# Small experts multiplied as plain fp32 in column groups, their units mixed between those of the large experts

### What does this kernel compute?

```python
def _moe(h, w_router, b_router, w1, w3, w2):   # h (264, 1024); w1, w3 (8, 1024, 3584); w2 (8, 3584, 1024)
    logits = h @ w_router + b_router
    top_l, top_e = lax.top_k(logits, 2)         # two of eight experts for each token
    gates = jax.nn.softmax(top_l, axis=-1)
    ...
    # every expert e, on the rows xg of the tokens that chose it
        return (jax.nn.silu(xg @ w1[e]) * (xg @ w3[e])) @ w2[e]
    ...
    # the rows go back to their tokens, weighted by the gates
```

### What was edited?

The places become three heavy ones (208, 176 and now 128 rows, all in the big expert's manner) and five small ones (32, 32, 32, 64, 32 rows). The units of the small ones are no longer cast: TensorE multiplies the fp32 weights from the ring, the rows standing still in groups of 32 columns (64 for one place), each group writing its own 32 (64) partitions of one bank. The four parts are then added and turned by a matmul. The 210 small units and the 126 heavy ones form one order: 16 small units, then heavy units with the small ones spread evenly behind them, then the last 8 small ones. A heavy w1 and w3 now share one pair of PSUM banks, and w2 follows one group behind instead of two. The small rows are gathered once for four places. The core of the diff:

```diff
-BIG = (208, 176)
+GATE_AT, GATE_ROWS_AT = 10, 24
+
+
+BIG = (208, 176, 128)
+CAPS = (32, 32, 32, 64, 32)
+PLACES = (None, 4, 5, 3, 6)
+SLOT_ROWS = BIG + (64, 32, 32, 32)
+SLOTS = len(SLOT_ROWS)
 WIDE = max(BIG)
-SLOT_ROWS = BIG + (P,) + 4 * (SMALL,)
-SLOTS = len(SLOT_ROWS)
-SEQUENCE = (("small", 0), ("big", 0), ("small", 1), ("big", 1), ("small", 2), ("large", 0), ("small", 3), ("small", 4))
-FIXED = len(SEQUENCE)
+FIRST_ROWS = CAPS[0]
+SMALL_AT = (0, *(sum(CAPS[1:s]) for s in range(1, len(CAPS))))
+SMALL_ALL = sum(CAPS[1:])
+FIXED = len(BIG) + len(CAPS)
 MAX_LOOPED = 5
-SLOT_OF = {("big", b): b for b in range(len(BIG))}
-SLOT_OF["large", 0] = len(BIG)
-SLOT_OF.update({("small", q): len(BIG) + q for q in range(1, 5)})
 GROUPS = FE // 256
-BEHIND = 2
+BEHIND = 1
...
+SMALL_GROUPS = (("w1", 0), ("w3", 0), ("w1", 1), ("w3", 1), ("w1", 2), ("w3", 2), ("both", 3))
+NG = len(SMALL_GROUPS)
+
+
+def small_units():
+
+
+    units, ends, turns, outs = [], [], [], []
+    for group in range(NG * len(CAPS) + 2):
+        s, g = divmod(group, NG)
+        if s < len(CAPS):
+            kind, p = SMALL_GROUPS[g]
+            if kind == "both":
+                units += [(s, "w1", p, 0), (s, "w1", p, 1), (s, "w3", p, 0), (s, "w3", p, 1)]
+            else:
+                units += [(s, kind, p, i) for i in range(4)]
+            ends.append(len(units) - 1)
+            turns.append(len(units) - 1 + (group >= 2))
+        if group >= 2:
+            s, i = divmod(group - 2, NG)
+            units += [(s, "w2", i // 2, 2 * (i % 2) + part) for part in range(2)]
+            if i == NG - 1:
+                outs.append(len(units) - 1)
+    return units, ends, turns, outs
...
+LEAD_UNITS, LAST_UNITS = 16, 8
+
+
+def merged():
+
+    order = [("small", i) for i in range(LEAD_UNITS)]
+    spread = len(SMALL_UNITS) - LEAD_UNITS - LAST_UNITS
+    i = LEAD_UNITS
+    for h in range(HEAVY):
+        order.append(("heavy", h))
+        while i < LEAD_UNITS + spread * (h + 1) // HEAVY:
+            order.append(("small", i))
+            i += 1
+    return order + [("small", k) for k in range(i, len(SMALL_UNITS))]
+
+
+MERGED = merged()
+UNITS_ALL = len(MERGED)
+SMALL_POS = [MERGED.index(("small", i)) for i in range(len(SMALL_UNITS))]
+HEAVY_POS = [MERGED.index(("heavy", h)) for h in range(HEAVY)]
+CAST_AT = [max(HEAVY_POS[h] - 4, HEAVY_POS[h - WBUF] if h >= WBUF else 0) for h in range(HEAVY)]
+LOWER_AT = [min(CAST_AT[h] + 1, HEAVY_POS[h] - 1) for h in range(HEAVY)]
...
+        small_sums, small_product = banks[:, 2, :], banks[:, 3, :]
...
-                    at = 0 if kind == "w1" else 2
-                    if j:
-                        pe.wait_ge(ev("big_h1_kept" if kind == "w1" else "big_h3_kept"), count)
+                    if kind == "w3":
+                        pe.wait_ge(ev("big_h1_kept"), count + 1)
+                    elif count:
+                        pe.wait_ge(ev("big_h3_kept"), count)
+                    if kind == "w1" and j == 0:
+                        pe.wait_ge(ev("big_x_ready"), 4 * b + 4)
                     hi, lo = (x.rearrange("p (k n) -> p k n", k=KC) for x in (hi, lo))
                     for m in range(2):
                         c = slice(m * P, (m + 1) * P)
                         for k in range(KC):
-                            pe.matmul(banks[:, at + m, 0:2 * width], hi[:, k, c], x_big[b][:, k, :],
+                            pe.matmul(banks[:, m, 0:2 * width], hi[:, k, c], x_big[b][:, k, :],
                                       start=(k == 0), stop=False, skip_group_check=True)
-                            mm = pe.matmul(banks[:, at + m, 0:width], lo[:, k, c], x_big[b][:, k, 0:width],
+                            mm = pe.matmul(banks[:, m, 0:width], lo[:, k, c], x_big[b][:, k, 0:width],
                                            start=False, stop=(k == KC - 1), skip_group_check=True)
                 mm.then_inc(ev("moe_units_used"), 1)
...
+            def turn_small(group):
+
+                n = CAPS[group // NG]
+                pe.wait_ge(ev("small_rows_kept"), group + 1)
+                for i in range(4):
+                    rows = small_rows[:, i * P:(i + 1) * P]
+                    if n == 64:
+                        mm = pe.transpose(small_sums[:, i * P:(i + 1) * P], rows, ident[:, :])
+                    else:
+                        mm = pe.matmul(small_sums[:, i * 64:(i + 1) * 64], rows, fold32[:, :], start=True, stop=True)
+                mm.then_inc(ev("small_turned"), 1)
+
+            def small_unit(i):
+
+                s, kind, p, part = SMALL_UNITS[i]
+                u = SMALL_POS[i]
+                n = CAPS[s]
+                w = ring[:, pos_of(u), :]
+                pe.wait_ge(slot_sem[pos_of(u)], moe_loaded(u))
+                if kind == "w2":
+                    if part % 2 == 0:
+                        pe.wait_ge(ev("small_g_ready"), NCH * s + p + 1)
+                        if p == 0 and part == 0 and s:
+                            pe.wait_ge(ev("small_out_kept"), s)
+                    g = small_g[p % 2]
+                    for t in (2 * part, 2 * part + 1):
+                        c = (2 * n * (t % 4) + n * (t // 4)) if CHUNKS[p][1] == 2 else n * t
+                        for half in range(2):
+                            r = 64 * half + (32 * (t % 2) if n == 32 else 0)
+                            first = p == 0 and (t < 2 if n == 32 else t == 0)
+                            last = p == NCH - 1 and (t >= 2 if n == 32 else t == 3)
+                            mm = pe.matmul(small_product[r:r + n, :], g[:, c:c + n], w[:, (t % 2) * 1024 + half * 512:(t % 2) * 1024 + half * 512 + 512],
+                                           start=first, stop=last, skip_group_check=True)
+                else:
+                    if part == 0 and (kind, p) != ("w3", NCH - 1):
+                        group = NG * s + (2 * p + (kind == "w3") if p < NCH - 1 else NG - 1)
+                        if group:
+                            lit, made = lit_and_made(group - 1)
+                            pe.wait_ge(ev("small_lit_ready"), lit)
+                            if made:
+                                pe.wait_ge(ev("small_g_ready"), made)
+                        if group == 0:
+                            pe.wait_ge(ev("first_x_ready"), 1)
+                        elif s and p == 0 and kind == "w1":
+                            pe.wait_ge(ev("small_x_ready"), 3)
+                    x = small_x(s)
+                    wide = CHUNKS[p][1]
+                    for kk in range(4 // wide):
+                        k = 4 // wide * part + kk
+                        for half in range(wide):
+                            at = half if wide == 2 else int(kind == "w3")
+                            r = 64 * at + (32 * (k % 2) if n == 32 else 0)
+                            mm = pe.matmul(small_sums[r:r + n, :], x[:, k, :], w[:, kk * 512 * wide + half * 512:kk * 512 * wide + half * 512 + 512],
+                                           start=(k < 2 if n == 32 else k == 0), stop=(k >= KC - 2 if n == 32 else k == KC - 1),
+                                           skip_group_check=True)
+                mm.then_inc(ev("moe_units_used"), 1)
+                for group in range(NG * len(CAPS)):
+                    if i == TURN_BEHIND[group]:
+                        turn_small(group)
...
+            def fixed():
+                for u, (kind, i) in enumerate(MERGED):
+                    if kind == "small":
+                        small_unit(i)
+                    else:
+                        heavy_unit(i)
+                    if u == SMALL_GATHER_AT:
+                        gather_rest()
+                    if u in GATES_AT:
+                        gate_rows_of(GATES_AT[u])
+                    if u in GATHER_AT:
+                        gather_big(*GATHER_AT[u])
+                    if u in Y_AT:
+                        y_part(*Y_AT[u])
...
+            def cast(h):
+
+                u = HEAVY_POS[h]
+                act.wait_ge(slot_sem[pos_of(u)], moe_loaded(u))
+                if h >= WBUF:
+                    act.wait_ge(ev("moe_units_used"), WBUF + HEAVY_POS[h - WBUF] + 1)
+                else:
+                    act.wait_ge(psum_filled, where[("p2", 3), 1] + 1)
+                act.copy(w_unit(h)[0], ring[:, pos_of(u), :]).then_inc(ev("moe_hi_ready"), 1)
...
+            def small_unit(i):
+                if i in SUMS_END:
+                    act.wait_ge(ev("moe_units_used"), WBUF + SMALL_POS[i] + 1)
+                    act.copy(small_rows, small_sums).then_inc(ev("small_rows_kept"), 1)
+                if i in TURN_BEHIND:
+                    group = TURN_BEHIND.index(i)
+                    if SMALL_GROUPS[group % NG][0] != "w3":
+                        act.wait_ge(ev("small_turned"), group + 1)
+                        turned, _, n = turned_of(group)
+                        lit = small_lit[:, 0:n]
+                        if len(turned.shape) == 3:
```

(193 more changed lines are left out.)

667 lines of the change are left out of this document (266 added, 401 removed).

### What did one profiled run look like?

How to read it: one execution, slowest core, us unless ns; L and a number is a source line. 1 busy time by engine, 2 the same in 40 slices (tenths; PEclk the granted TensorE clock), 3 DMA queues, 4 the chain that set the end, 5 groups by cost and what they waited for, 6 DMA issues and landing times.

```text
span 1817.8 us, 25530 instructions
## 1 busy us (share of the span) xinstructions
PE 1712.3 (94%) x10252; PEld 1445.3 (80%) x10252; DVE 1361.0 (75%) x1525; ACT 1012.6 (56%) x1033; POOL 20.4 (1%) x78
## 2 busy tenths in 40 slices
PE   7989899999899998999999999999999999999995
PEld 4856579999789886798888768999877778777774
DVE  4787465454699669977666798877689888898997
ACT  2333253443536358854443687444477767777883
POOL 1000000000000000000000000000000000000000
PEclk9989899999989989999999999999999999999998
DMA  9677877655832629996666799777689999899992
GB/s 336 216 266 276 299 258 255 212 168 193 257 121 93 235 76 357 394 308 198 207 206 207 261 388 376 240 233 236 226 310 388 385 335 358 325 395 373 394 395 90
DMA packets 237929, 492.88 MB, mean 271 GB/s; under 512 B 9167, under 2 KB 129431, under 8 KB 237790
## 3 DMA queue, kind: packets, MB, share of 16 engines
q1 hardware_dynamic: 236781, 486.94, 75.4%
q0 software_dynamic: 1024, 4.25, 0.7%
HBM read 487.76 MB, written 4.35 MB: 271 GB/s over the span
## 4 chain that ended last, share of the span: by engine, by line
PE 73%; DVE 16%; ACT 6%; issue 2%; DVEq 0%; ACTq 0%
PE banks L581 15%; DVE w_lo L2158 10%; PE banks L1113 10%; PE banks L1236 10%; PE banks L1101 6%; PE banks L1238 4%; PE banks L1203 4%; ACT w_hi L1504 4%; PE banks L1216 4%; PE banks L872 4%; PE banks L1071 3%; PE banks L892 3%; PE banks L981 2%; PE banks L1043 1%; PE banks L637 1%
## 5 line engine op out<-in xcount | busy, mean ns | idle before, releaser
L2158 DVE TENSOR_TENSOR w_lo<-ring,w_hi 128x2048 fp32r<-128x2048 f32 x336 | 761.2, 2288 | 190.9 <-ACT w_hi L1504 190.4
L1504 ACT CAST w_hi<-ring 128x2048 fp32r<-128x2048 f32 x333 | 631.5, 1909 | 365.1 <-PE banks L1238 143.1
L1113 PE MATMUL banks<-w_hi,x_s 128*128 128x512 f32 x560 | 232.4, 415 | 32.4 <-DVE w_lo L2158 31.6
L1236 PE MATMUL banks<-x_all,w_hi 128*128 128x416 f32 (+1 forms) x896 | 259.6, 362 | 0.9 <-DVE w_lo L2158 0.9
L1238 PE MATMUL banks<-x_all,w_lo 128*128 128x208 f32 (+1 forms) x896 | 224.7, 251 | 0.0
L1113 PE MATMUL banks<-w_lo,x_s 128*128 128x512 f32 x560 | 223.5, 399 | 0.0
L1689 DVE TENSOR_TENSOR w_lo<-ring,w_hi 128x1024 fp32r<-128x1024 f32 x124 | 143.8, 1203 | 86.2 <-ACT w_hi L1326 85.3
L581 PE MATMUL banks<-h_hi,w_hi 128*128 128x264 f32 x672 | 197.9, 295 | 3.5 <-DVE arow_sb L1656 1.1
L581 PE MATMUL banks<-h_lo,w_hi 128*128 128x264 f32 x672 | 194.8, 290 | 0.0
L581 PE MATMUL banks<-h_hi,w_lo 128*128 128x264 f32 x672 | 194.7, 290 | 0.0
L1326 ACT CAST w_hi<-ring 128x1024 fp32r<-128x1024 f32 x124 | 121.5, 1032 | 120.8 <-PE banks L581 49.5
(11 more groups left out here) (411 smaller groups left out, 2549.8 us busy)
## 6 DMA issues: line engine op xcount, KB each, us to landing
ring<-in_moe_w_dram SPq DMA_DIRECT2D x336, 1024.0 KB, 7.0
ring<-in_ada_w_dram SPq DMA_DIRECT2D x48, 1024.0 KB, 7.2
ring<-in_ffn_w_dram SPq DMA_DIRECT2D x30, 1024.0 KB, 7.5
ring<-in_attn_w_qkv_dram SPq DMA_DIRECT2D x12, 1024.0 KB, 10.1
ring<-in_conv_w_pw_dram SPq DMA_DIRECT2D x12, 1024.0 KB, 12.2
ring<-in_cache_k_dram SPq DMA_DIRECT2D x16, 512.0 KB, 7.3
ring<-in_cache_v_dram SPq DMA_DIRECT2D x14, 512.0 KB, 6.5
ring<-in_attn_w_o_dram SPq DMA_DIRECT2D x4, 1024.0 KB, 7.5
```

The source lines that it names most:

```text
L1113: mm = pe.matmul(bk[:, b * 512:(b + 1) * 512], x, y, start=(k == 0 and i == 0), stop=(k == KC - 1 and i == len(x_passes(k, hi, lo)) - 1), ...
L1236: pe.matmul(banks[:, at + m, 0:2 * width], hi[:, k, c], x_big[b][:, k, :], start=(k == 0), stop=False, skip_group_check=True)
L1504: act.copy(w_unit(n)[0], ring[:, pos_of(n), :]).then_inc(ev("moe_hi_ready"), 1)
L2158: dve.tensor_tensor(lo, ring[:, pos_of(n), :], hi.bitcast(F32), ALU.subtract).then_inc(ev("moe_lo_ready"), 1)
```

### What were the times without the change?

| what | value |
|---|---|
| median of 3 runs (lowest to highest) | 1822.27 us (1816.88 to 1823.75) |
| profiled execution, span from its first to its last instruction | 1817.8 us |
| TensorE matmuls (PE) busy | 1712.3 us, 94% |
| weight loads of TensorE (PEld) busy | 1445.3 us, 80% |
| VectorE (DVE) busy | 1361.0 us, 75% |
| ScalarE (ACT) busy | 1012.6 us, 56% |
| low parts on VectorE (L2158), 336 of 128x2048 | 761.2 us, 2288 ns each |
| casts on ScalarE (L1504), 333 of 128x2048 | 631.5 us, 1909 ns each |
| loads of expert weights, 336 of 1024 KB | 7.0 us from issue to landing |

### What did the forecast say?

The prediction took the DMA loads as the bound: from about 680 us, 915 to 945 us of loading plus 25 us of tail gave 1620 to 1650; with about 25 us of stalls it predicted 1665 us, range 1615 to 1740.

### Did it help?

The edit saved 4.4% of the run time.

The kernel became faster: 1740.43 us (1737.14 to 1743.16, 4 runs) beside 1820.6 us before, a ratio of 0.9556 (95% interval 0.9536 to 0.9575). The forecast was 1665 us in a range of 1615 to 1740, so the time lies at the upper edge of the range, 0.4 us past it: the gain is 80 us where 155 were expected.

A forecast was written before the change was run, and what follows sets the result against it.

The forecast's parts named there:

- The main cause: Mixture of experts: small experts leave TensorE idle, the first big one the queues (208 GB/s); interleaving their units uses both.
- The column groups: Small units on TensorE: priced like adaLN rows, 1.0 to 1.3 us for 32 rows, about twice for 64, some 280 us for 210.
- groups that run one after another: Small units on TensorE: 840 matmuls would take 995 us beside 514, the time about 2200 us; slower had chance 0.04.
- The DMA needs more: Mixture from about 680 us on: loads need 915 to 945 us, TensorE with turns and gathers about 850.
- Both terms of the sum: Mixture: loads, with heavy units at 2.95 to 3.2 us each, 915 to 945 us; TensorE about 850 us.
- The stalls: First third of the mixture, TensorE level with the DMA, waits for the shared pair of banks: about 25 us added.

### Why was the prediction right in its direction and short by half in its size?

**The main cause, confirmed.** The kernel became 80 us faster because the units of small experts now lie between those of the large ones. The forecast said that small experts leave TensorE idle and heavy ones the loads, and that mixing their units fills both. So it is: the loads beside the 208-row expert went from 208 to 327 GB/s, and the whole mixture of experts from 308 to 333 GB/s, 1042 us instead of 1119. With the mixing undone and all else of the change kept, the kernel took 1925.9 us, 185 us more than with it. The rest of the change does not pay by itself in that order; it even costs 104 us against the kernel before, since the heavy units without small ones between them wait 43 us for the one pair of PSUM banks (1.1 us with mixing), and the 128-row expert in its new manner runs at 232 GB/s where it ran at 342. Plain fp32 alone could not give the 80 us: the small experts loaded at 342 to 392 GB/s before (374 on the mean of five stretches) and at 407 as plain blocks without mixing, so by an estimate from these rates it saves 0.2 us a unit, some 47 us for 210. That plain fp32 is what makes the mixing fit is argued and was not run alone: TensorE was busy 1074 of the 1119 us of the mixture before and 959 of 1042 after, so mixing the old units alone had 45 us of idle TensorE to win.

**The column groups, confirmed.** The price of a small unit was taken from an earlier stage of the same kernel, the adaLN layer, which multiplies in the same form: 1.0 to 1.3 us for 32 rows and twice that for 64, some 280 us for all 210. It is 1.06 and 1.94 us where all groups are used; only the narrow last chunk costs more, 1.91 and 3.54 us, as its w1 and w3 units each fill half of the groups. The products of all small units add up to 279 us of TensorE. The Trainium skill says in "TensorEngine Tiling (Array Packing)", Performance Considerations, that a stationary side of 32 columns can be tiled four times and one of 64 twice. The trace agrees, with 3.54 us in one group of 64, 1.94 in two, and 1.06 in four of 32. The case in which the forecast would have been slower, groups that run one after another, did not come about.

**"The DMA needs more" was wrong.** The forecast set the loads at 915 to 945 us and TensorE at 850, and took the end from the loads. With half of every small load left out (110 MB less) the kernel took 1725.0 us, only 15 less than with all of it. TensorE set the pace: of the 1042 us of the mixture it was busy 959 and idle 83, and none of its waits was directly for a load. Both terms of the sum were off. The heavy units were priced at 2.95 to 3.2 us each from a stretch at 356 GB/s and one at a share of 0.63, but mixed with small ones they arrive at 383 GB/s (last expert, share 1.03), which is 2.74 us a unit of 1.05 MB. And TensorE was busy 959 us, not 850, a part of it at the lower clock: the 279 us of the small units were as counted, but turns, gathers, gates and scatter took 116 us where 56 were left for them, and the heavy units the remaining 564 where 514 were counted. Two pieces can be read: a w1 or w3 unit of the 128-row expert takes 3.8 us (1503.08 to 1506.90 us in its timeline) and not the 2.9 that the rate of the 208-row expert gave for its columns, and the gathers, scatters and gates at the borders hold TensorE while the loads wait for a free buffer. With a large part of that border work left out the kernel took 1703.0 us, 37 less, and the rate at the first border rose from 249 to 303 GB/s. That the time still came to the edge of the range is partly luck: the loads were priced too high and TensorE too low, and with heavy units at 2.74 us the same sum would have come out 25 to 55 us lower.

**The stalls were mis-sized: 25 us were allowed, and one kind of them cost 57.** The forecast looked for them at the one pair of PSUM banks that w1 and w3 now share, and there TensorE waited 1.1 us. It waited 59 us for the low parts of heavy units: VectorE works in order, and the subtraction stood behind the sum and product of the heavy unit three places earlier, which VectorE can only begin when TensorE has finished that unit. Two small units, 2 us, do not cover that chain of 5 us from the sum to the end of the low part. Behind such a wait of 3.35 us two records took 1.05 us that took 0.63 three microseconds later, at a granted clock of 0.76 where it had been 1.00. With the subtraction moved one place ahead, and nothing else, the kernel took 1683.8 us, the waits for low parts fell from 59 to 5 us, and the clock beside the first expert rose from 0.96 to 0.99. The idle time of TensorE fell by 41 us and its busy time, for the same work, by 17, as its granted clock over the whole execution rose from 0.949 to 0.955. That leaves 19 us to the forecast of 1665. In that kernel the two limits come level: the loads run at a share of 0.96 over the mixture, and TensorE is busy 941 of 984 us.

**A second guess fell too.** After the result it seemed that TensorE sets the pace beside the first expert and the loads beside the last, so that small units should be moved forward. With 84, 73 and 29 of them instead of 62 each the kernel took 1752.9 us, 12 more. The rate beside the first expert was 328 GB/s where it had been 327, and the waits for low parts grew from 59 to 80 us. The likely reason, which was not run apart, is that every heavy unit there then had two small ones before it, the spacing that makes the subtraction wait.

What stays open is the rest of the idle time at the borders (16.5 us for the gates), the clock beside the last expert (0.91 even with the subtraction moved), and how the border work and the waits add up: the two were not taken out together.

### What carries over to other kernels?

When units that are bound by loads and units that are bound by arithmetic are mixed, the gain can come from the mixing, as here, but the in-order queues of the helping engines must be re-planned with it: work that prepares the next operand belongs ahead of work that waits for the last product. When such a kernel is to be priced, sum the busy engine's gathers, scatters and turns at every border, and test which side binds by halving the loads before you balance anything. A rate in bytes taken from a stage that is bound by something else is not the price of its transfers.

### What did the runs show of the hardware that was not expected?

- A stretch of plain small units with nothing else loads at 407 GB/s (share 1.03), above the 392 of the small experts before.
- The price of a product is not its columns alone. In the 208-row expert a pair of products with 416 and 208 columns starts every 0.30 us (0.48 ns a column), in the 128-row expert a pair with 256 and 128 every 0.23 us (0.60 ns a column). In the kernel after, a load of 128 x 128 weights is recorded at 189 and 193 ns beside the one and at 196 and 199 beside the other; that these loads bound the shorter pair was not tried.
- After a wait of 3.35 us two records of 512 columns took 1.05 us that take 0.63 a few microseconds later (granted clock 0.76 and 0.90 in the two stretches of 5 us, 1.00 before). In the kernel with half of the loads the waits of that kind repeat to the first digit behind the point (28.2 us in 10 waits), and the granted clock of the mixture is again 0.96.
